# A two-layer block on one core: filler matmuls in more waits, side jobs in halves, top-k rounds inside an attention, and router weights split in two

## The edit

Fillers (`keep_busy`) are put in front of ten waits: in the recurrent branch, around the first attention, in routing, before the experts' gather, and ahead of and inside the second attention. `side_proj` can be run in two halves of its contraction, and two side jobs of the recurrent branch are spread over two waits each. In the second block the top-k rounds of the later query block are issued between the units of the attention `ATT2`, and the VectorE half of the next slot's split stands behind that attention instead of ahead of it. The router's weights are split into a high and a low part in `h_hi` and `h_lo`, and the logits are 32 matmuls on fp32r operands instead of 16 on float32 ones.

```diff
--- before.py
+++ after.py
@@ -753,6 +753,7 @@
             ins.then_inc(S_("rw_sig"), 1)
             split_all(QKV0)
             proj(RW0 + 2)
+            act.wait_ge(S_("smallw_loaded"), 16)
             act.wait_ge(S_("rw_kksum"), 1)
             nc.scalar.activation(two["sq"].rearrange("p j s -> p (j s)"), ps[:, 3, :], ACT.Sqrt).then_inc(S_("rw_kknorm"), 1)
             nc.scalar.activation(g_tok.rearrange("p t s -> p (t s)"), ps[:, 2, :], ACT.Copy).then_inc(S_("g_ready"), 1)
@@ -835,6 +836,7 @@
             nc.scalar.activation(hss[:, 0:8], hss[:, 0:8], ACT.Sqrt, bias=RMS_EPS, scale=1.0 / P).then_inc(
                 S_("head_std"), 1)
             norm(2)
+            nc.scalar.activation(h_hi[:, 0, 0:20 * KD], sw("router"), ACT.Copy).then_inc(S_("router_hi"), 1)
             for n in range(OUT0, MOE0):
                 proj(n, evacuate=False)
 
@@ -1036,13 +1038,15 @@
                                  [P, 2, 2, HD]), ALU.mult)
                 ins.then_inc(S_("att_out"), 1)
 
-            def attention(u0, u1):
+            def attention(u0, u1, rounds=()):
 
                 for i in range(u0, u1 + 4):
                     if i < u1:
                         max_unit(i)
                     if u0 <= i - 1 < u1 and units[i - 1]["kind"] == "da":
                         combine_unit(i - 1)
+                    if i - u0 < len(rounds):
+                        top_round(*rounds[i - u0])
                     if u0 <= i - 4 < u1 and (i - 4) % QUAD == QUAD - 1:
                         out_quad(i - 4)
 
@@ -1386,6 +1390,9 @@
                 ins = tt(vg, vg, hrs[:, 4 * t:4 * t + 4].unsqueeze(2).broadcast_to([P, 4, P]), ALU.mult)
             ins.then_inc(S_("mixed_ready"), 1)
             norm(2)
+            dve.wait_ge(S_("router_hi"), 1)
+            tt(h_lo[:, 0, 0:20 * KD], sw("router"), h_hi[:, 0, 0:20 * KD].bitcast(F32), ALU.subtract).then_inc(
+                S_("router_lo"), 1)
             for n in range(OUT0, MOE0):
                 proj(n, residual=True)
 
@@ -1479,11 +1486,12 @@
                 link(tt(s_, s_, cst("causal")[:, S * t:S * t + w], ALU.add))
                 if t:
                     split_all(HYB0 + 7)
-                for r in range(TOP_ROUNDS):
-                    top_round(t, r)
+                else:
+                    for r in range(TOP_ROUNDS):
+                        top_round(t, r)
+            dve.wait_ge(S_("bias_loaded"), 16)
+            attention(*ATT2, rounds=[(T - 1, r) for r in range(TOP_ROUNDS)])
             split_all(HOUT0)
-            dve.wait_ge(S_("bias_loaded"), 16)
-            attention(*ATT2)
             attention(*ATT3)
             norm(6)
             for n in range(HOUT0, FFB0):
@@ -1587,16 +1595,18 @@
                 last[1].then_inc(S_("b_used"), 1)
                 last[2].then_inc(S_("d_used"), 1)
 
-            def side_proj(n, t, c=None):
+            def side_proj(n, t, c=None, steps=range(KD)):
 
                 job, s = side_job(n, t), n % 2
-                if job >= T:
+                if steps[0]:
+                    pass
+                elif job >= T:
                     pe.wait_ge(S_("side_out"), job - 1)
                 else:
                     pe.wait_ge(S_("evacuated"), evac_until(RW0 + 1))
                 wv = [w[:, s, :].rearrange("p (k c) -> p k c", k=KD) for w in (w_hi, w_lo)]
                 w = P * len(side[n])
-                for k in range(KD):
+                for k in steps:
                     if not t and k in PIECE_STEPS:
                         for half in ("hi", "lo"):
                             pe.wait_ge(S_(f"{half}_{PIECE_STEPS[k]}"), n + 1)
@@ -1605,7 +1615,8 @@
                                [v[:, k, 0:w] for v in wv], k == 0, k == KD - 1)
                     if t and k in (2, 5):
                         last[2].then_inc(S_("a_used" if k == 2 else "b_used"), 1)
-                last[2].then_inc(S_("d_used" if t else "side_psum"), 1)
+                if k == KD - 1:
+                    last[2].then_inc(S_("d_used" if t else "side_psum"), 1)
 
             def scores_unit(u):
                 un = units[u]
@@ -1649,6 +1660,8 @@
                 for i in range(u0, u1 + 3):
                     if i < u1:
                         scores_unit(i)
+                    if i == u0 + 1 and u0 == ATT2[0]:
+                        keep_busy(ps[:, 7 - u0 // QUAD % 2, :], 10)
                     if u0 <= i - 2 < u1:
                         trans_unit(i - 2)
                     if u0 <= i - 3 < u1:
@@ -1713,6 +1726,7 @@
 
             def experts_by_group():
 
+                keep_busy(ps[:, 6, :], 8)
                 pe.wait_ge(S_("sel_ready"), 1)
                 gather(0)
                 for g in range(GROUPS):
@@ -1816,8 +1830,9 @@
             ins.then_inc(S_("rw_kksum"), 1)
             side_proj(QKV0, 0)
             side_proj(QKV0, 1)
+            pe.wait_ge(S_("evacuated"), evac_until(RW0 + 2))
+            keep_busy(ps[:, 4, :], 24)
             pe.wait_ge(S_("elem_done"), 1)
-            pe.wait_ge(S_("evacuated"), evac_until(RW0 + 2))
             for j in range(2):
                 for t in range(T):
                     flip(ps[:, 4, S * t + P * j:S * t + P * j + P], rw_x[:, 4 + j, P * t:P * t + P])
@@ -1866,6 +1881,7 @@
                         ins = mm(ps[:, 4 + g, c], prod[:, u, :], invt[:, u, :], start=True, stop=True)
                     ins.then_inc(S_("inv_mm"), 1)
             pe.wait_ge(S_("inv_ready"), 2 * len(LEVELS))
+            first_half, second_half = range(KD // 2), range(KD // 2, KD)
             for c in range(T):
                 if c:
                     pe.wait_ge(S_("s0_ready"), 1)
@@ -1878,11 +1894,17 @@
                     ins = mm(r, l2t[:, 4 * c + h, :], v_tok[:, c, HD * h:HD * h + HD], start=c == 0, stop=True)
                 ins.then_inc(S_("rw_rhs"), 1)
                 if c == 0:
-                    side_proj(QKV0 + 2, 1)
+                    side_proj(QKV0 + 2, 1, None, first_half)
+                else:
+                    side_proj(QKV0 + 3, 1, None, first_half)
                 pe.wait_ge(S_("rhs_ready"), c + 1)
                 for h in range(4):
                     ins = mm(ps[:, 2, HD * h:HD * h + HD], invt[:, 4 * c + h, :], rhs_sb[:, h, :], start=True, stop=True)
                 ins.then_inc(S_("rw_u"), 1)
+                if c == 0:
+                    side_proj(QKV0 + 2, 1, None, second_half)
+                else:
+                    side_proj(QKV0 + 3, 1, None, second_half)
                 pe.wait_ge(S_("u_ready"), c + 1)
                 if c == 0:
                     for h in range(4):
@@ -1904,7 +1926,6 @@
                 ins.then_inc(S_("rw_out"), 1)
                 if c == 0:
                     side_proj(QKV0 + 3, 0)
-            side_proj(QKV0 + 3, 1)
             side_proj(QKV0 + 4, 0)
             norm(1)
             side_proj(QKV0 + 4, 1)
@@ -1912,6 +1933,7 @@
                 for t in range(T):
                     side_proj(n, t, 1 if n == MEM0 and not t else None)
             pe.wait_ge(S_("rw_y_out"), T)
+            keep_busy(ps[:, 4, :], 8)
             pe.wait_ge(S_("qk_scaled"), 1)
             for a in range(2):
                 for h in range(4):
@@ -1926,8 +1949,10 @@
                         o = S * j + P * t
                         ins = flip(ps[:, 4 + a, o:o + P], v[:, t, P * j:P * j + P])
             ins.then_inc(S_("qk_tr"), 1)
+            keep_busy(ps[:, 6, :], 4)
             pe.wait_ge(S_("qk_ready"), 2)
             attention(*ATT1)
+            keep_busy(ps[:, 0, :], 16)
             norm(2, ("mixed_ready", 1))
             for n in range(OUT0, MOE0):
                 proj(n, 2 if n == OUT0 else None)
@@ -1935,22 +1960,26 @@
 
             norm(3, added=("evacuated", evac_until(MOE0 - 1)))
             pe.wait_ge(S_("xt_lo"), 4 * 3 + 4)
-            rw = sw("router").rearrange("p (k c) -> p k c", k=KD)
+            pe.wait_ge(S_("router_lo"), 1)
+            rw = [w[:, 0, 0:20 * KD].rearrange("p (k c) -> p k c", k=KD) for w in (h_hi, h_lo)]
             for k in range(KD):
-                for x in (xT_hi, xT_lo):
-                    ins = mm(ps[0:20, 3, 0:S], rw[:, k, :], x[:, k, :].bitcast(F32), start=k == 0 and x is xT_hi,
-                             stop=k == KD - 1 and x is xT_lo)
+                for w in range(2):
+                    for x in (xT_hi, xT_lo):
+                        ins = mm(ps[0:20, 3, 0:S], rw[w][:, k, :], x[:, k, :], start=k == 0 and w == 0 and x is xT_hi,
+                                 stop=k == KD - 1 and w == 1 and x is xT_lo)
             ins.then_inc(S_("logits_psum"), 1)
             pe.wait_ge(S_("logits"), 1)
             for t in range(T):
                 ins = nc.tensor.transpose(ps[:, t, 0:20], rt_lt[0:20, P * t:P * t + P], ident[0:20, 0:20])
             ins.then_inc(S_("route_psum"), 1)
+            keep_busy(ps[:, 6, :], 16)
             pe.wait_ge(S_("route_top"), 1)
```

(4 more changed lines are left out.)

## The program it belongs to

```python
# first block
proj = rms_norm(x) @ w_in                      # q, k, v, recurrent columns, memory query
o = concat(diff_attention(...), rwkv7_time_mix(...), memory_attention(...))
x = x + o @ w_out
g_logits, e_logits = xn @ w_gr + b_gr, xn @ w_er + b_er   # 4 groups, 16 experts
... # best group, best two experts in it
y = y + gate[:, e:e + 1] * (silu(xt @ w_gate[e]) * (xt @ w_up[e]) @ w_down[e])
# second block, even layer: half the heads dilated, half sparse
score = einsum(relu(q_idx . k_idx), w_idx)
_, idx = lax.top_k(score, 64)                   # keys that each query keeps
...
h = h + 0.5 * swiglu(rmsnorm(h, g), w1, w3, w2)
```

## Where the time went without the edit

| | |
|---|---|
| time, median of 3 runs | 1657.49 us (1656.17 to 1658.48) |
| the profiled execution | 1659.05 us, its span 1657.0 us |
| granted TensorE clock, mean over the span | 0.955 |
| TensorE busy | 1555.2 us, 94% |
| VectorE busy | 1142.3 us, 69% |
| ScalarE busy | 814.0 us, 49% |
| chain that ended last | PE 86%, DVE 8%, ACT 4% |

### Profiler output for the unedited kernel

One profiled execution on the slowest core, in us unless ns is written; L12 is line 12 of the kernel. 1 busy time (PEld: TensorE's weight loads), 2 busy tenths in 40 slices (PEclk: granted clock), 3 DMA queues, 4 the chain that ended last, 5 costly groups with the idle time before them and its releaser, 6 DMA issues.

```text
span 1657.0 us, 26987 instructions
## 1 busy us (share of the span) xinstructions
PE 1555.2 (94%) x9148; PEld 1356.1 (82%) x9148; DVE 1142.3 (69%) x1740; ACT 814.0 (49%) x1308; POOL 44.3 (3%) x53
## 2 busy tenths in 40 slices
PE   7898786999999999999999999999999999999997
PEld 6788674898888967888898888888788878888886
DVE  5754864798788857777648467777777764667775
ACT  6423542677677744444445454444444445654442
POOL 1120000000000000000000100000000000000000
PEclk9898688999999999999998599999999999999999
DMA  6312221699889966555443055555455544245652
GB/s 257 115 51 90 77 94 53 215 352 353 299 297 349 346 226 203 190 189 190 138 167 116 17 189 193 188 189 190 152 189 189 190 153 153 72 158 190 190 190 76
DMA packets 82149, 299.67 MB, mean 181 GB/s; under 512 B 9279, under 2 KB 9407, under 8 KB 81953
## 3 DMA queue, kind: packets, MB, share of 16 engines
q1 hardware_dynamic: 79632, 289.97, 51.9%
q0 software_dynamic: 2160, 8.66, 1.7%
q10 hardware_dynamic: 288, 0.12, 0.0%
HBM read 297.59 MB, written 1.11 MB: 180 GB/s over the span
## 4 chain that ended last, share of the span: by engine, by line
PE 86%; DVE 8%; ACT 4%; issue 1%; DMA 1%; POOL 0%; DVEq 0%; SPq 0%; POOLq 0%; ACTq 0%
PE ps L1693 17%; PE ps L1518 15%; PE ps L1519 14%; PE ps L1520 14%; PE ps L1691 10%; PE ps L1524 3%; PE ps L1690 3%; PE ps L1645 2%; DVE w_lo L931 2%; PE ps L1617 1%; PE ps L1710 1%; ACT w_hi L545 1%; PE ps L1785 1%; ACT arena L602 1%; DVE xT L970 1%
## 5 line engine op out<-in xcount | busy, mean ns | idle before, releaser
L931 DVE TENSOR_TENSOR w_lo<-raw,w_hi 128x1024 fp32r<-128x1024 f32 x549 | 655.0, 1224 | 216.7 <-ACT w_hi L545 215.3
L545 ACT ACTIVATE w_hi<-raw 128x1024 fp32r<-128x1024 f32 x549 | 549.3, 1055 | 339.3 <-PE ps L1520 306.3
L1693 PE MATMUL ps<-xT,w_hi 128*128 128x512 f32 x1232 | 439.5, 396 | 0.0
L1691 PE MATMUL ps<-xT,w_lo 128*128 128x256 f32 x1408 | 364.5, 279 | 0.0
L1691 PEld LDWEIGHTS ps<-xT,w_lo 128*128 128x128 f32 x1408 | 265.3, 188 | 16.1
L1693 PEld LDWEIGHTS ps<-xT,w_hi 128*128 128x128 f32 x1232 | 231.2, 188 | 47.1
L1518 PE MATMUL ps<-w_hi,xT 128*128 128x256 f32 (+2 forms) x848 | 262.9, 310 | 7.2 <-DVE w_lo L931 3.8
L1519 PE MATMUL ps<-w_lo,xT 128*128 128x256 f32 (+2 forms) x848 | 252.7, 298 | 0.0
L1520 PE MATMUL ps<-w_hi,xT 128*128 128x256 f32 (+2 forms) x848 | 252.5, 298 | 0.0
L1518 PE MATMUL ps<-w_hi,h_hi 128*128 128x512 f32 x480 | 188.4, 392 | 4.4 <-DVE h_lo L1127 4.4
L1519 PE MATMUL ps<-w_lo,h_hi 128*128 128x512 f32 x480 | 187.8, 391 | 0.0
(11 more groups left out here) (315 smaller groups left out, 1631.6 us busy)
## 6 DMA issues: line engine op xcount, KB each, us to landing
raw<-in_wstream SPq DMA_DIRECT2D x549, 512.0 KB, 5.0
arena<-bias_rows POOLq DMA_DIRECT2D x2, 2048.0 KB, 12.1
const<-in_const POOLq DMA_DIRECT2D x1, 1112.0 KB, 7.5
x_res<-in_x SPq DMA_DIRECT2D x2, 512.0 KB, 4.2
arena<-in_mem POOLq DMA_DIRECT2D x1, 1024.0 KB, 5.3
out<-arena SPq DMA_DIRECT2D x2, 512.0 KB, 2.7
smallw<-in_smallw POOLq DMA_DIRECT2D x1, 768.0 KB, 4.9
prow<-in_prow POOLq DMA_DIRECT2D x1, 512.0 KB, 5.6
```

What stands on the lines that cost most here:

```text
L545: nc.scalar.activation(w_hi[:, slot, lo:hi], raw[:, slot, lo:hi], ACT.Copy).then_inc(S_(f"hi_{part_}"), 1)
L931: tt(w_lo[:, slot, lo:hi], raw[:, slot, lo:hi], w_hi[:, slot, lo:hi].bitcast(F32), ALU.subtract).then_inc(S_(f"lo_{part_}"), 1)
L1691: low = mm(bank[:, 0:S], w_lo[:, s, c:c + P], xT_hi[:, k, :], start=False, stop=False)
L1693: last = mm(bank, w_hi[:, s, c:c + P], both, start=False, stop=k == KD - 1)
```

## Forecast, written ahead of the run

TensorE was taken to bound nearly every touched stage, often at 1.2 instead of 2.4 GHz. Gains of 8, 7, 3, 5, 4 and 6 us, less 3 us of overruns, sum to minus 30 us: 1628 us, range 1612 to 1645.

## Measured

The edit saved 1.1% of the run time.

The kernel with the change takes 1653.43 us in the median of 20 runs (1638.6 to 1667.93), the kernel before 1658.44 us in the median of its 20 (1656.17 to 1678.63). The ratio of the means is 0.9892, 95% interval [0.9863, 0.9921], or 17.9 us less; it leaves out, as a slower state, the nine runs of the change at 1663 us and above, and none of the kernel before, and with only the lower group of each the means are 1641.4 and 1658.2 us, 16.8 us apart. The rows here are of a further execution of the same kernel, 1650.41 us with a span of 1648.6 us and a mean granted clock of 0.971, in which that fall is short.

The account below looks back on a forecast made before the run.

Parts of the forecast that it names:

- The bursts fit their waits: Recurrent branch and routing: 24 fillers (7.2 us) and 16 (4.8 us) about fill waits of 6.7 and 4.8 us.
- 3 us in all for overruns: Fillers running past the end of their waits: plus 3 us in the sum.
- Router and gather, minus 8 us: Router logits in single-pass matmuls at about half of 7.1 us, minus 3 us; gather and small matmuls before it, minus 5 us.
- Recurrent branch, minus 8 us: Some 12 us at clock 0.50 after the first wait, about as much before the second chunk's end: minus 8 us.
- First attention and its projection, minus 7 us: About 35 us at clock 0.50, but partly VectorE's: minus 7 us.
- Second and third attention, minus 10 us: Attention from 900 to 950 us, at clock 0.50 throughout: minus 4 us in its first half, minus 6 us in its second.
- The second, forecast at minus 4 us: First half of the 900 to 950 us attention: VectorE's with over 7 us of top rounds, gives back only 4 us.
- The third, forecast at minus 6 us: Second half: up to 12 us to be had, halved because the clock can fall in a new 3.5 us split wait.

## Looking back

### Why the prediction was right on the whole, and where its terms missed

The main cause is the granted clock of TensorE, kept up by matmuls whose results nobody reads. Without the ten new bursts of these fillers the kernel takes 0.9963 of the time before, with them 0.9892: about 12 of the 17.9 us are theirs. Where the traces show the fillers' gain is ahead of the second attention, which the kernel without them reaches 5.4 to 9.7 us later, at 894.1 instead of 884.4 to 888.7 us; the rest of the 12 us is in the times alone. About 6 us are what else the change does, taken together: 3.3 us of it are the router's logits, and the side jobs in halves and the moved top-k rounds were not measured apart. The prediction was 1628 us in a range of 1612 to 1645 us. By the ratio the kernel lands at 0.9892 of the 1657.5 us that the prediction started from, 1639.6 us; by the plain median of all its runs it lands at 1653.4 us. Its direction and mechanism hold; its sum, minus 30 us, is too large, and the median of all runs lies above the range. The trace of before had one execution in which the sliding-window attention kept its clock, and nothing in the forecast allowed for others.

- **The bursts fit their waits: right.** It was reckoned that 24 and 16 fillers of 0.30 us about fill waits of 6.7 and 4.8 us, with 3 us in all for overruns. A new filler takes 0.26 us, and waits of 1.3 and 1.0 us are left behind the bursts.
- **Router and gather, minus 8 us: right.** With the router's split weights and the fillers from the logits to the gather alone, the stage from the router's first matmul to the experts' first one goes from 32.8 to 25.6 us, minus 7.2. At full clock the logits take 3.8 instead of 7.1 us, and the gather 7.2 instead of 10.1 us at a clock of 1.00. The logits were priced right with a wrong reading: 32 records were taken for 32 four-pass matmuls, which single-pass ones would have cut to a quarter and not to the half that was reckoned with. The kernel has 16 float32 matmuls there, and the trace shows two records for each. They took 7.1 us, and the 32 fp32r ones 3.8 us, so one of these costs 0.27 of a float32 one. The Trainium skill's page "FP8 and Floating Point Precision", section "TensorE Precision Notes", gives four passes for true FP32; the trace's ratio is close to that.
- **Recurrent branch, minus 8 us: a quarter to 60% of it.** The branch ends 4.9 us earlier in one trace of the change, 2.0 and 2.8 us in two others, and 0.5 us earlier in the kernel without the new bursts. The clock is 0.98 at 66 to 70 us where it was 0.50, but most of the branch is a chain that waits on VectorE between small matmuls: the triangular inverse, from its first product to its last, takes 34.5 us in every trace. Time at the lower clock was counted as if TensorE set the pace in it.
- **First attention and its projection, minus 7 us: missed.** From its first scores to the router it takes 72.0 instead of 72.3 us. The clock still falls in it, to a mean of 0.71 from 189 to 219 us: 17.8 us of the attention are at the lower clock, against 16.7 us before. The bursts around it bought nothing that the traces show. The attention got longer, 31.0 instead of 29.6 us, and 32.2 us in the kernel without the new bursts, so they are not the reason either. The fall now meets the memory units at its end, in which TensorE has twice the transposes; that this is the reason is argued, not tested.
- **Second and third attention, minus 10 us: missed by the most.** The two together go from 48.9 to 47.1 us. The second, forecast at minus 4 us, gave 5.2: from its first scores to the third's it takes 19.9 instead of 25.1 us. The clock stays up in it, as forecast, but eight rounds of the top-k search of about 0.9 us, which VectorE did while TensorE was busy with projections, now stand between its units, one every 2.03 us. The third, forecast at minus 6 us, lost 3.4: from its first scores to its last values it takes 27.2 instead of 23.8 us. It was given half a kept clock, but in the traces of the change it runs at 0.50: from the first matmul behind the wait for the split of the weights to its end it takes 21.9 us, as from the same matmul before, and the wait of 3.7 us comes on top. The forecast halved the gain because the clock might fall in this wait. That is not how it was lost: the clock falls at 906 us, while the wait starts at 908 us, and it falls too with the split moved back. In the traced run without the new bursts the two attentions took 42.9 us, with the clock back up for 7 us between two falls, so beside the moved rounds no gain of the fillers over the two together is shown. With the rounds and the split put back ahead of the second attention, and the fillers kept, the two take 39.2 us, 9.7 less than before, and the kernel 1636.3 us, 0.985 of before. The moved order is thus a loss of some 7 us on the path, as large as the gain in router and gather.
- **Not foreseen: the sliding-window attention.** No line of the change touches it. In some executions the clock falls at its start and stays down for up to 51 us, until past its end, and it takes 47.0 instead of 29.2 us. These 17.8 us are most of what lies between the two groups of times of the change, 1639 to 1650 and 1661 to 1668 us. With 16 fillers at its start none of 12 runs was in the upper group, against 13 of 29 without them. The kernel before has 10 of 50 times at 1665 to 1680 us as well, which may be the same fall; none of them was traced. Whether the change makes them more frequent or they vary with the chip isn't settled.

The trace of the change at 1650.4 us, without the 4.0 us of a short fall in that attention, is 12.4 us shorter than the one of before, not 17.9. What is missing is found in the trace of the kernel with 16 more fillers in the sliding-window attention, 1643.1 us. Up to that attention it is the same program, and it gets there 17.4 us earlier than the kernel before. Against the execution at 1650.4 us it is 1.9 us later at the router. It then gains 1.6 us up to the experts' first matmul, 2.7 us in the experts' scatter, 1.5 us in the second and third attention and 1.1 us behind them. In each of these four places the clock is down for a shorter time or not at all: at 592 to 599 us it does not fall, and from the start of the third attention on it is down for 24 instead of 34 us. So these 5.0 us are a difference in the clock between executions. That the untraced runs near 1641 us are like this one is an inference from their equal mean clock, 0.979.

On the clock itself, the Trainium skill's page "TensorE: Matmul & The Clock Gate", section "What's actually happening", says that "the default state is throttled, and activity releases the throttle". The traces agree in part: behind the third attention the clock came back at 940 us, in dense projections. But with the same matmuls of the third attention it came back at 927 us in one execution and not before its end at 934 us in another, although TensorE counted as busy for 20.9 of 21 us there. Being counted as busy did not settle whether the clock returned.

### What to carry to other kernels

Look for stretches at the lower granted clock in which the engine counts as fully busy, and fill the wait ahead of them; size the burst from the wait and from one filler's measured time. Then see in the trace whether the clock stayed: the bursts around the first attention did not keep it, and it spent 17.8 us at the lower clock all the same. Count the gain only where TensorE, not the engine it alternates with, sets the pace at full clock, and never move another engine's hidden work into the stretch that has just been made faster. Take several executions before and after: a long attention at the edge of the clock's fall was worth as much as the whole change, 17.8 against 17.9 us.

### What the runs showed of the hardware

- The sliding-window attention, which the change leaves as it is, took 29.2 us at a clock of 1.00 throughout (in the kernel before), and with the change 33.2 us with the clock down for 10 us and 47.0 us with it down for 51 us.
- Which stretches are at the lower clock differs between executions of the same instructions: the experts' scatter had 7 us of it in one and none in another, the third attention and what follows 34 and 24 us.
- In the same 5 us of the sliding-window attention (1405 to 1410 us) TensorE was busy for 5.00 us at either clock, with 44 matmuls at 1.00 and 24 at 0.50.
- The clock fell without a long wait ahead of it: at the end of the second attention it fell at 906 us, after TensorE had been busy for 3.52 of the 5 us from 900 us on, with no idle stretch over 0.93 us.
